# Hybrid attention/gMLP layer: scores issued after the transposes, and a new spread of the filler matmuls

## The chip, the cores and the metric

One core of a Trainium2 chip runs the kernel. The metric is device microseconds (us) of one execution, and the figure quoted is the median of three runs.

## What is computed

A decoder layer over 512 tokens of width 1024, all in float32. `x` is projected to queries, three pairs of keys and values, gates, the two halves of a gMLP unit and 2048 merge gates. Attention has 8 heads of width 64 in 2 groups and three branches (compressed blocks, selected blocks, window). With 512 tokens every block is selected and the window covers everything, so the selected and the window branch are both plain causal attention over the 512 keys:

```python
s_s = jnp.einsum('bqgrd,bgqnkd->bgrqnk', qb, gk)      # branch "selected"
p_s = masked_softmax(s_s, m_s)
s_w = jnp.einsum('bqgrd,bkgd->bgrqk', qb, kw)         # branch "window"
p_w = masked_softmax(s_w, m_w)
out = gb[..., 0:1] * o_cmp + gb[..., 1:2] * o_sel + gb[..., 2:3] * o_win
...
merged = g_nsa * (o_nsa @ w_branch_nsa) + g_sgu * (o_sgu @ w_branch_sgu)
h = layer_norm(ALPHA * x + merged @ w_out)
ffn = (silu(h @ w_ffn_gate) * (h @ w_ffn_up)) @ w_ffn_down
out = layer_norm(ALPHA * h + ffn)
```

## The kernel before

Each float32 operand is split into a high and a low part in a faster matmul format (names ending in h and l), and a product is three matmuls (`mm3`, L1253) or two (`mm2`, L1261 and L1262). ScalarE (ACT) writes the high part by a copy, VectorE (DVE) the low part by a subtraction. Five engines run their own instruction lists, joined by semaphores; each list is written out by hand.

The attention stage is one loop of 51 steps that all engines follow, `for i in range(N_STEPS + 3)`. A step stands for one query tile `qt` of 128 tokens, one group `g`, one pair of heads `pr` and one branch `br`; `br` is the fastest index, so steps come in periods of three: branch 0 and 1 (the two causal softmaxes, called SOFT), branch 2 (compressed, whose probabilities are ready beforehand). The tiles come in the order 0, 1, 3, 2, twelve steps (four periods) each; a tile `qt` has 128*(qt+1) keys. The stages of one step are spread over later iterations:

- iteration i: scores S(i) on TensorE (PE), one bank per head; the masking and row minimum on DVE (L1077, "max" below), which frees the bank; the exponential on ACT (L779) for both heads.
- iteration i+1: DVE inverts the row sums, multiplies by the gate and scales head 0 (L1039 to L1043, "norm"); GpSimd (POOL, L573) scales head 1.
- iteration i+2: PE transposes the probabilities (T(i), L1265), ACT makes the high part `pth` (L605, "hi"), DVE the low part `ptl` (L887, "lo", `lo_prob`).
- iteration i+3: PE multiplies them with the values (PV(i)). After three branches ACT (`take_o`) and DVE take the sum out.

Between these PE does filler work: 96 pieces of the merge projection (`merge_piece`, three matmuls with 512 columns each). `FILL_AT[i]` says how many pieces are done before iteration i, worked out from `FILL_SHARE` (by tile, -1 for the last three iterations), `FILL_BRANCH` (by i modulo 3) and `FILL_FIRST` (pieces ahead of iteration 0). Every 16 pieces use up one weight block of 128x2048; the block for two units later is split in four parts of 512 columns, two parts in each of two iterations with i modulo 3 = 2 (`QUARTERS`); ACT makes the high part in that iteration (L771), DVE the low part (`lo_quarter`) one iteration later. ACT also copies each finished 8 pieces out (`take_merge`, L681). In iteration 2 DVE also weighs the compressed probabilities (`weigh_cmp`, L1024 to L1031).

The order inside an iteration before the change: PE: S(i), PV(i-3), T(i-2), filler. DVE: norm(i-1), max(i), weight parts, lo(i-2), `weigh_cmp`, output. ACT: hi(i-2), output, weight parts, exp(i), `take_merge`. Memory transfers are issued from the sync queue by the weight blocks' semaphores and are not touched.

Of the kernel before, what the change touches and what calls it, by code (L numbers as in the profile page):

```python
# [16 lines left out]
def build_layer(nc, T):  # L17
# [54 lines left out]


    TILE_ORDER = (0, 1, 3, 2)
    FILL_SHARE = {0: 1.0, 1: 1.1, 2: 1.0, 3: 1.1, -1: 0.95}
    FILL_BRANCH = (2.75, 1.75, 2.2)
    FILL_FIRST = 3
    BIAS_COLS = 704


# [24 lines left out]
    with ExitStack() as ctx:  # L105
# [166 lines left out]
        def arrived(u):  # L272

            if u < U_FILL0:
                return u % 2, 32 * (u // 2)
            if u <= U_BRANCH:
                return 0, 32 * (U_FILL0 // 2 - 1) + 32 * (u - U_FILL0 + 1)
            return u % 2, 32 * (u // 2) + LATE[u % 2]
# [71 lines left out]
        def fills_done(i):  # L350

            return FILL_AT[i] // KD
# [237 lines left out]
        def _(act):  # L590
# [159 lines left out]
            for i in range(N_STEPS + 3):  # L750
                if 2 <= i < N_STEPS + 2:
                    a = i - 2
                    n = 2 * P * (STEPS[a][0] + 1)
                    if a >= 1 and PT_BANKS[a]:
                        act.wait_ge(pv_done, a)
                    for b in range(PT_BANKS[a]):
                        act.wait_ge(pt_done, PT_BEFORE[a] + b + 1)
                        w = min(512, n - 512 * b)
                        if STEPS[a][3] == 2:
                            hi(pch[:, :], ps[:, PT0, 0:P]).then_inc(pt_hi, 1)  # L760
                        else:
                            hi(pth[:, 512 * b:512 * b + w], ps[:, PT0 + b, 0:w]).then_inc(pt_hi, 1)
                if i >= 5 and i % 3 == 2:
                    take_o((i - 5) // 3)

                for u, quarter in QUARTERS[i]:
                    if quarter == 0:
                        act.wait_ge(w_arrived[0], arrived(u)[1])
                        act.wait_ge(w_used, u - 1)
                    part = slice(512 * quarter, 512 * quarter + 512)  # L770
                    last = act.copy(wh[:, u % 2, part], stage[0][:, part])  # L771
                    last.then_inc(quarter_hi if quarter < 3 else w_hi, 1)
                if i in SOFT:
                    a = SOFT[i]
                    n = P * (STEPS[i][0] + 1)
                    for hh in range(2):
                        p = prob[:, a % 2, hh, 0:n]
                        act.wait_ge(s_max, 2 * a + hh + 1)
                        act.activation(p, p, ACT.Exp, bias=nmax[:, a % 2, hh:hh + 1], scale=-1.0,  # L779
                                       accum_out=rsum[:, a % 2, hh:hh + 1]).then_inc(s_exp, 1)  # L780
                while f_out < fills_done(i + 1):
                    u = U_FILL0 + f_out // 2
                    take_merge(4 + f_out, u, f_out % 2 == 1)
                    f_out += 1


            for k in range(4):
# [83 lines left out]
        def _(dve):  # L871
# [195 lines left out]
            for i in range(N_STEPS + 3):  # L1067
                if i - 1 in SOFT:
                    norm_prob(i - 1)
                if i in SOFT:  # L1070
                    a = SOFT[i]
                    n = P * (STEPS[i][0] + 1)
                    if a >= 2:
                        dve.wait_ge(pt_done, PT_BEFORE[SOFT_STEPS[a - 2] + 1])
                    for hh in range(2):
                        dve.wait_ge(s_done, 2 * a + hh + 1)
                        dve.tensor_tensor_reduce(out=prob[:, a % 2, hh, 0:n], in0=ps[:, hh, 0:n], in1=mask[:, SEQ - n:SEQ],  # L1077
                                                 scale=1.0, scalar=-NEG, op0=ALU.add, op1=ALU.min,
                                                 accum_out=nmax[:, a % 2, hh:hh + 1]).then_inc(s_max, 1)
                if i >= 1:  # L1080
                    for u, quarter in QUARTERS[i - 1]:
                        lo_quarter(u, quarter)
                if 2 <= i < N_STEPS + 2:
                    lo_prob(i - 2)
                if i == 2:
                    weigh_cmp()
                if i >= 5 and i % 3 == 2:
                    w = (i - 5) // 3
                    qt, g, pr, _ = STEPS[3 * w]
                    r = slice(DH * g, DH * g + DH)  # L1090
                    dve.wait_ge(o_hi, 2 * w + 2)
                    lo(otop[r, 2 * pr:2 * pr + 2, :], ps[r, O0 + w % 2, 0:2 * P].rearrange("p (k t) -> p k t", k=2),
                       oth[r, 2 * pr:2 * pr + 2, P * qt:P * qt + P]).then_inc(o_top, 1)
                    if qt == TILE_ORDER[-1]:
                        dve.wait_ge(o_top, w + 1)
                        dve.tensor_tensor(otl[r, 2 * pr:2 * pr + 2, P * qt:P * qt + P], otop[r, 2 * pr:2 * pr + 2, :],
                                          obot[r, 2 * pr:2 * pr + 2, :], ALU.add).then_inc(o_end, 1)
            for u, quarter in QUARTERS[N_STEPS + 2]:
                lo_quarter(u, quarter)

# [150 lines left out]
        def _(pe):  # L1251
# [194 lines left out]

            fill(FILL_AT[0])
            for i in range(N_STEPS + 3):
                if i in SOFT:
                    qt, g, pr, br = STEPS[i]  # L1450
                    n = P * (qt + 1)
                    for hh in range(2):
                        if i == 0:
                            pe.wait_ge(sc_max, 1)
                        else:
                            pe.wait_ge(s_max, 2 * SOFT[i] - 1 + hh)
                        mm2(ps[:, hh, 0:n], q_t(g)[:, 2 * pr + hh, P * qt:P * qt + P], k_t(ath, br, g)[:, 0:n],
                            k_t(atl, br, g)[:, 0:n], True, True).then_inc(s_done, 1)
                if i >= 3:
                    a = i - 3  # L1460
                    qt, g, pr, br = STEPS[a]
                    w = a // 3
                    if br == 0 and w >= 2:
                        pe.wait_ge(o_top, w - 1)
                    out = ps[:, O0 + w % 2, 0:2 * P]
                    if br < 2:
                        if a == 0:
                            pe.wait_ge(vs_ok, 4)
                        for kt in range(qt + 1):
                            if kt % 2 == 0:  # L1470
                                pe.wait_ge(pt_lo, PT_BEFORE[a] + kt // 2 + 1)
                            c = slice(2 * P * kt, 2 * P * (kt + 1))
                            last = mm2(out, v_t[:, br, kt, g, :, :], pth[:, c], ptl[:, c],
                                       br == 0 and kt == 0, False)
                    else:
                        pe.wait_ge(pt_lo, PT_BEFORE[a] + PT_BANKS[a])
                        for hh in range(2):
                            last = mm2(out[:, P * hh:P * hh + P], vz[:, g, 2 * pr + hh, :, :], pch[:, :], pcl[:, :],
                                       False, hh == 1)
                    last.then_inc(pv_done, 1)  # L1480
                if 2 <= i < N_STEPS + 2:
                    a = i - 2
                    qt, g, pr, br = STEPS[a]
                    if a == 0:
                        pe.wait_ge(sgu_ok, 4)
                    if br < 2:
                        s = SOFT[a]
                        for b in range(PT_BANKS[a]):
                            for hh in range(2):
                                if b == 0:  # L1490
                                    pe.wait_ge(p_ok[hh], s + 1)
                                for kt in range(2 * b, min(2 * b + 2, qt + 1)):
                                    at = 2 * P * (kt % 2) + P * hh
                                    last = transpose(ps[:, PT0 + b, at:at + P], prob[:, s % 2, hh, P * kt:P * kt + P])
                            last.then_inc(pt_done, 1)
                    elif pr == 0:
                        if a == 2:
                            pe.wait_ge(pcmp_ok, 1)
                        transpose(ps[:, PT0, 0:P],
                                  pcmp[:, g, qt, :, :].rearrange("p k n -> p (k n)")).then_inc(pt_done, 1)  # L1500
                fill(FILL_AT[i + 1])


# [168 lines left out]
```

## Time and profile before

| what | us |
|---|---|
| runs (median; lowest to highest) | 764.06; 763.5 to 765.74 |
| the profiled execution's own time | 765.74 |
| its span, first to last instruction | 764.0 |
| PE busy in the span | 739.3 (97%) |
| DVE busy | 378.6 (50%) |
| ACT busy | 306.3 (40%) |
| POOL busy | 111.8 (15%) |
| chain that ended last, PE's share | 89% |

The attention loop lies between about 161 and 298 us of the span. A row of the timeline gives the start in us from the span's start, the duration, the engine, the line, the operation, what it writes and reads with the shapes, how many were merged (x8), and in brackets how long the engine was idle ahead of it and who released it. Durations of matmuls overlap, since they are pipelined: what a matmul costs is the distance from its start to the next start.

### The profile page before, as it was taken

To read this page: it belongs to the slowest core of one execution; us is meant where nothing else is said; L and a number is where in the kernel's file an instruction comes from. 1 tells how busy PE (TensorE), PEld (TensorE's weight loads), DVE (VectorE), ACT (ScalarE), POOL (GpSimd) and SP (SyncE) were. 2 spreads that over 40 slices of the span, in tenths; PEclk is the share of its full clock that TensorE was granted. 3 is DMA by queue.
4 is the path that set the end of the run, shared out by engine and by line. 5 is a ranking of instruction groups with operands and counts; after the bars stand their busy time and mean duration, and the time that the engine had idled before them with its cause. 6 is when DMAs were issued, how large, how long until landed. Compare 5 with 4: busy or idle time off the path is not lost.

```text
span 764.0 us, 9665 instructions
## 1 busy us (share of the span) xinstructions
PE 739.3 (97%) x3709; PEld 623.3 (82%) x3709; DVE 378.6 (50%) x649; ACT 306.3 (40%) x467; POOL 111.8 (15%) x134
## 2 busy tenths in 40 slices
PE   7999997989999999999999999999999999999995
PEld 5889886868888897888789888888888888888884
DVE  2423267786778785675783232223322242233575
ACT  3522277456667676522344133323321232122511
POOL 2507070402334331000020000000000000000011
PEclk9999999999999999999999999999999999999998
DMA  9424214210111203634502322333233312332202
GB/s 262 146 86 153 68 56 149 72 55 1 56 56 56 56 1 104 227 110 163 169 24 73 125 91 73 110 110 105 63 106 110 110 59 107 111 110 71 94 28 82
DMA packets 57167, 72.73 MB, mean 95 GB/s; under 512 B 3856, under 2 KB 44336, under 8 KB 57136
## 3 DMA queue, kind: packets, MB, share of 16 engines
q1 hardware_dynamic: 57136, 72.32, 29.5%
q8 instruction: 20, 0.33, 0.2%
q14 instruction: 11, 0.09, 0.0%
HBM read 70.21 MB, written 2.10 MB: 95 GB/s over the span
## 4 chain that ended last, share of the span: by engine, by line
PE 89%; DVE 5%; issue 3%; ACT 2%; DMA 1%; POOL 0%; POOLq 0%; SPq 0%; ACTq 0%; DVEq 0%
PE ps L1253 79%; PE ps L1265 4%; PE ps L1261 3%; PE ps L1262 3%; DVE prob L1077 1%; DMA arena<-in_x 1%; DVE ptl L887 1%; DVE stat L1137 0%; POOL y L585 0%; ACT prob L779 0%; DVE atl L931 0%; DVE arena L1016 0%; DVE y L1162 0%; DVE wl L887 0%; DVE wl L877 0%
## 5 line engine op out<-in xcount | busy, mean ns | idle before, releaser
L877 DVE TENSOR_TENSOR wl<-stage,wh 128x2048 fp32r<-128x2048 f32 (+1 forms) x49 | 111.6, 2277 | 206.7 <-ACT wh L602 177.5
L1253 PE MATMUL ps<-wh,xh 128*128 128x512 f32 (+1 forms) x384 | 149.2, 388 | 0.0
L1253 PE MATMUL ps<-wh,xl 128*128 128x512 f32 (+1 forms) x384 | 147.4, 384 | 0.0
L1253 PE MATMUL ps<-wl,xh 128*128 128x512 f32 (+1 forms) x384 | 147.4, 384 | 0.0
L1253 PE MATMUL ps<-ath,wh 128*128 128x512 f32 (+1 forms) x384 | 146.2, 381 | 0.0
L1253 PE MATMUL ps<-atl,wh 128*128 128x512 f32 (+1 forms) x384 | 146.1, 380 | 0.0
L1253 PE MATMUL ps<-ath,wl 128*128 128x512 f32 (+1 forms) x384 | 146.1, 380 | 0.0
L602 ACT CAST wh<-stage 128x2048 fp32r<-128x2048 f32 x37 | 70.5, 1906 | 166.1 <-PE ps L1253 166.1
L1253 PEld LDWEIGHTS ps<-wh,xl 128*128 128x128 f32 x384 | 72.7, 189 | 14.1
L1253 PEld LDWEIGHTS ps<-wh,xh 128*128 128x128 f32 x384 | 72.7, 189 | 13.7 <-DVE wl L877 0.3
L1253 PEld LDWEIGHTS ps<-wl,xh 128*128 128x128 f32 x384 | 72.8, 190 | 13.5
L1253 PEld LDWEIGHTS ps<-ath,wl 128*128 128x128 f32 x384 | 72.2, 188 | 13.8
L1253 PEld LDWEIGHTS ps<-atl,wh 128*128 128x128 f32 x384 | 72.2, 188 | 13.7
L1253 PEld LDWEIGHTS ps<-ath,wh 128*128 128x128 f32 x384 | 72.2, 188 | 13.5
L585 POOL TENSOR_TENSOR y<-y,lnb 128x320 f32<-128x320 f32 x8 | 12.6, 1574 | 456.3 <-DVE y L1162 456.3
L1253 PE MATMUL ps<-xh,wh 128*128 128x512 f32 x128 | 54.7, 427 | 0.0
L573 POOL TENSOR_SCALAR prob<-prob,rinv 128x128 f32<-128x128 f32 (+3 forms) x32 | 40.9, 1277 | 93.6 <-DVE rinv L1040 93.6
L1253 PE MATMUL ps<-xh,wl 128*128 128x512 f32 x128 | 50.8, 397 | 0.0
L1253 PE MATMUL ps<-xl,wh 128*128 128x512 f32 x128 | 50.6, 395 | 0.0
L842 ACT ACTIVATE hid_sg<-ps 128x512 f32<-128x512 f32 x22 | 13.2, 598 | 75.2 <-PE ps L1253 75.2
L1216 DVE TENSOR_TENSOR fact<-hid_sg,ps 128x512 f32 (+1 forms) x22 | 15.1, 687 | 56.4 <-PE ps L1253 56.4
L779 ACT ACTIVATE prob<-prob,nmax 128x128 f32<-128x128 f32 (+3 forms) x64 | 35.5, 559 | 13.4 <-DVE nmax L1077 13.3
(236 smaller groups left out, 1036.2 us busy)
## 6 DMA issues: line engine op xcount, KB each, us to landing
stage<-in_w_in SPq DMA_DIRECT2D x28, 512.0 KB, 4.5
stage<-in_w_ffn_gate SPq DMA_DIRECT2D x22, 512.0 KB, 4.6
stage<-in_w_ffn_up SPq DMA_DIRECT2D x22, 512.0 KB, 4.5
stage<-in_w_ffn_down SPq DMA_DIRECT2D x22, 512.0 KB, 3.9
stage<-in_w_out SPq DMA_DIRECT2D x8, 512.0 KB, 4.6
arena<-in_x SPq DMA_DIRECT2D x8, 256.0 KB, 5.5
stage<-in_w_in SPq DMA_DIRECT2D x8, 256.0 KB, 5.8
stage<-in_w_branch_nsa SPq DMA_DIRECT2D x4, 512.0 KB, 7.1
```

The source lines that it names most:

```text
L573: pool.tensor_scalar(prob[:, a % 2, 1, 0:n], prob[:, a % 2, 1, 0:n], rinv[:, a % 2, 1:2], None, ALU.mult).then_inc(p_ok[1], 1)
L585: pool.tensor_tensor(y[:, m, BIAS_COLS:D], y[:, m, BIAS_COLS:D], lnb[:, ln, BIAS_COLS:D], ALU.add).then_inc(h_ok[1], 1)
L602: act.copy(wh[:, slot, :], stage[slot][:, :]).then_inc(w_hi, 1)
L779: act.activation(p, p, ACT.Exp, bias=nmax[:, a % 2, hh:hh + 1], scale=-1.0, accum_out=rsum[:, a % 2, hh:hh + 1]).then_inc(s_exp, 1)
L842: act.activation(hid_sg[:, f, :], ps[:, f, :], ACT.Silu).then_inc(silu_ok, 1)
L877: dve.tensor_tensor(wl[:, slot, 0:n], stage[slot][:, 0:n], wh[:, slot, 0:n].bitcast(fp32), ALU.subtract).then_inc(w_lo, 1)
L887: return dve.tensor_tensor(dst, src, h.bitcast(fp32), ALU.subtract)
L1216: dve.tensor_tensor(fact[:, ds(2 * i + f, 1), :], hid_sg[:, f:f + 1, :], ps[:, 2 + f:3 + f, :], ALU.mult).then_inc(fact_ok, 1)
L1253: return pe.matmul(out, (sh, sh, sl)[i], (mh, ml, mh)[i], start=start and i == 0, stop=stop and i == 2)
L1261: pe.matmul(out, stationary, mh, start=start, stop=False)
L1262: return pe.matmul(out, stationary, ml, start=False, stop=stop)
L1265: return pe.transpose(out, in_, ident[0:k, 0:k])
```

## The change

On PE the block with the scores S(i) moves behind PV(i-3) and T(i-2), just ahead of the filler. On DVE `lo_prob(i-2)` moves ahead of max(i), and the weight parts move to the end of the iteration. On ACT exp(i) moves to directly behind hi(i-2), then come output and `take_merge`, and the weight parts are last. The filler is spread anew: 6 instead of 3 pieces ahead of iteration 0, more in tile 0 and fewer in tile 3, and more in iterations with i modulo 3 = 2. Worked out from the formulas, pieces per iteration of each period (before -> after):

```text
tile 0: (2,2,1)(2,2,1)(3,1,2)(2,1,2) -> (2,1,3)(2,1,3)(2,2,2)(3,1,3)
tile 1: (2,2,2)(2,2,1)(3,1,2)(3,1,2) -> (2,0,3)(2,1,2)(2,1,3)(2,1,2)
tile 3: (2,2,2)(2,2,2)(2,1,2)(3,1,2) -> (2,1,2)(2,0,3)(1,1,3)(1,1,2)
tile 2: (2,2,1)(2,2,2)(2,1,2)(2,1,2) -> (2,1,2)(2,1,3)(1,1,3)(1,1,3)
last three iterations: 2,1,2 -> 1,1,2
iterations with weight parts: 8 11 17 20 26 29 32 35 41 44 -> 5 8 14 17 23 26 32 35 41 44
```

```diff
--- before.py
+++ after.py
@@ -72,9 +72,9 @@
 
 
     TILE_ORDER = (0, 1, 3, 2)
-    FILL_SHARE = {0: 1.0, 1: 1.1, 2: 1.0, 3: 1.1, -1: 0.95}
-    FILL_BRANCH = (2.75, 1.75, 2.2)
-    FILL_FIRST = 3
+    FILL_SHARE = {0: 1.15, 1: 1.0, 2: 0.95, 3: 0.9, -1: 0.8}
+    FILL_BRANCH = (2.0, 1.0, 2.7)
+    FILL_FIRST = 6
     BIAS_COLS = 704
 
 
@@ -760,16 +760,6 @@
                             hi(pch[:, :], ps[:, PT0, 0:P]).then_inc(pt_hi, 1)
                         else:
                             hi(pth[:, 512 * b:512 * b + w], ps[:, PT0 + b, 0:w]).then_inc(pt_hi, 1)
-                if i >= 5 and i % 3 == 2:
-                    take_o((i - 5) // 3)
-
-                for u, quarter in QUARTERS[i]:
-                    if quarter == 0:
-                        act.wait_ge(w_arrived[0], arrived(u)[1])
-                        act.wait_ge(w_used, u - 1)
-                    part = slice(512 * quarter, 512 * quarter + 512)
-                    last = act.copy(wh[:, u % 2, part], stage[0][:, part])
-                    last.then_inc(quarter_hi if quarter < 3 else w_hi, 1)
                 if i in SOFT:
                     a = SOFT[i]
                     n = P * (STEPS[i][0] + 1)
@@ -778,10 +768,20 @@
                         act.wait_ge(s_max, 2 * a + hh + 1)
                         act.activation(p, p, ACT.Exp, bias=nmax[:, a % 2, hh:hh + 1], scale=-1.0,
                                        accum_out=rsum[:, a % 2, hh:hh + 1]).then_inc(s_exp, 1)
+                if i >= 5 and i % 3 == 2:
+                    take_o((i - 5) // 3)
+
                 while f_out < fills_done(i + 1):
                     u = U_FILL0 + f_out // 2
                     take_merge(4 + f_out, u, f_out % 2 == 1)
                     f_out += 1
+                for u, quarter in QUARTERS[i]:
+                    if quarter == 0:
+                        act.wait_ge(w_arrived[0], arrived(u)[1])
+                        act.wait_ge(w_used, u - 1)
+                    part = slice(512 * quarter, 512 * quarter + 512)
+                    last = act.copy(wh[:, u % 2, part], stage[0][:, part])
+                    last.then_inc(quarter_hi if quarter < 3 else w_hi, 1)
 
 
             for k in range(4):
@@ -1067,6 +1067,8 @@
             for i in range(N_STEPS + 3):
                 if i - 1 in SOFT:
                     norm_prob(i - 1)
+                if 2 <= i < N_STEPS + 2:
+                    lo_prob(i - 2)
                 if i in SOFT:
                     a = SOFT[i]
                     n = P * (STEPS[i][0] + 1)
@@ -1077,11 +1079,6 @@
                         dve.tensor_tensor_reduce(out=prob[:, a % 2, hh, 0:n], in0=ps[:, hh, 0:n], in1=mask[:, SEQ - n:SEQ],
                                                  scale=1.0, scalar=-NEG, op0=ALU.add, op1=ALU.min,
                                                  accum_out=nmax[:, a % 2, hh:hh + 1]).then_inc(s_max, 1)
-                if i >= 1:
-                    for u, quarter in QUARTERS[i - 1]:
-                        lo_quarter(u, quarter)
-                if 2 <= i < N_STEPS + 2:
-                    lo_prob(i - 2)
                 if i == 2:
                     weigh_cmp()
                 if i >= 5 and i % 3 == 2:
@@ -1095,6 +1092,9 @@
                         dve.wait_ge(o_top, w + 1)
                         dve.tensor_tensor(otl[r, 2 * pr:2 * pr + 2, P * qt:P * qt + P], otop[r, 2 * pr:2 * pr + 2, :],
                                           obot[r, 2 * pr:2 * pr + 2, :], ALU.add).then_inc(o_end, 1)
+                if i >= 1:
+                    for u, quarter in QUARTERS[i - 1]:
+                        lo_quarter(u, quarter)
             for u, quarter in QUARTERS[N_STEPS + 2]:
                 lo_quarter(u, quarter)
 
@@ -1446,16 +1446,6 @@
 
             fill(FILL_AT[0])
             for i in range(N_STEPS + 3):
-                if i in SOFT:
-                    qt, g, pr, br = STEPS[i]
-                    n = P * (qt + 1)
-                    for hh in range(2):
-                        if i == 0:
-                            pe.wait_ge(sc_max, 1)
-                        else:
-                            pe.wait_ge(s_max, 2 * SOFT[i] - 1 + hh)
-                        mm2(ps[:, hh, 0:n], q_t(g)[:, 2 * pr + hh, P * qt:P * qt + P], k_t(ath, br, g)[:, 0:n],
-                            k_t(atl, br, g)[:, 0:n], True, True).then_inc(s_done, 1)
                 if i >= 3:
                     a = i - 3
                     qt, g, pr, br = STEPS[a]
@@ -1498,6 +1488,16 @@
                             pe.wait_ge(pcmp_ok, 1)
                         transpose(ps[:, PT0, 0:P],
                                   pcmp[:, g, qt, :, :].rearrange("p k n -> p (k n)")).then_inc(pt_done, 1)
+                if i in SOFT:
+                    qt, g, pr, br = STEPS[i]
+                    n = P * (qt + 1)
+                    for hh in range(2):
+                        if i == 0:
+                            pe.wait_ge(sc_max, 1)
+                        else:
+                            pe.wait_ge(s_max, 2 * SOFT[i] - 1 + hh)
+                        mm2(ps[:, hh, 0:n], q_t(g)[:, 2 * pr + hh, P * qt:P * qt + P], k_t(ath, br, g)[:, 0:n],
+                            k_t(atl, br, g)[:, 0:n], True, True).then_inc(s_done, 1)
                 fill(FILL_AT[i + 1])
 
 
```

## Rows read from the trace of the kernel before

**Rows 1.** The chain that ended last, right behind the loop: start, us, what.

```profile
300.90 65.33 PE ps L1253 x288
```

**Rows 2.** Waits between 168 and 299 us: total, times, longest.

```profile
PEld ps L1261 <- DVE pcl L887: 2.5, 5, 0.9
```

**Rows 3.** Timeline of the loop's start, iterations 0 to 4.

```profile
163.63 0.33 PE L1261 MATMUL ps<-ath 128*128 128x128 f32 x1 [0.65 <-DVE nmax L1077]
...
167.58 0.36 PE L1261 MATMUL ps<-pth,vs 128*128 128x256 f32 x1 [0.36 <-DVE ptl L887]
...
169.63 1.23 DVE L1031 TENSOR_TENSOR pcmp<-pcmp,arena 128x1024 f32<-128x1024 f32 x1
...
171.12 0.33 PE L1261 MATMUL ps<-ath 128*128 128x128 f32 x1 [1.45 <-DVE nmax L1077]
```

**Rows 4.** Windows: busy us (x instructions) of PE, PEld, DVE, ACT, POOL; PE clock; DMA.

```profile
170.00:180.00 10.00, 8.88 (x44) 7.75 (x45) 5.78 (x28) 4.59 (x18) 2.09 (x3) 0.83 0.01 2
```

**Rows 5.** Timeline of tile 3 (512 keys), all engines.

```profile
232.14 0.17 DVE L1039 RECIPROCAL rinv<-rsum 128x2 f32<-128x2 f32 x1 [0.27 <-ACT prob L779]
...
232.94 0.68 DVE L1077 CUSTOM_DVE_ANT_0 prob<-ps,arena 128x512 f32<-128x512 f32 x1
...
233.67 0.73 ACT L779 ACTIVATE prob<-prob,nmax 128x512 f32<-128x512 f32 x1
...
235.00 1.06 PE L1265 MATMUL ps<-ident,prob 128*128 128x128 f32 x8
...
235.22 0.17 DVE L1039 RECIPROCAL rinv<-rsum 128x2 f32<-128x2 f32 x1 [0.78 <-ACT prob L779]
...
235.68 1.86 POOL L573 TENSOR_SCALAR prob<-prob,rinv 128x512 f32<-128x512 f32 x1 [1.22 <-DVE rinv L1040]
235.72 1.08 ACT L605 CAST pth<-ps 128x512 fp32r<-128x512 f32 x2
...
236.34 1.29 DVE L887 TENSOR_TENSOR ptl<-ps,pth 128x512 fp32r<-128x512 f32 x2 [0.23 <-ACT pth L605]
...
238.22 0.28 PE L1261 MATMUL ps<-pth,vs 128*128 128x256 f32 x1
...
239.17 1.04 PE L1265 MATMUL ps<-ident,prob 128*128 128x128 f32 x8
...
240.82 0.74 ACT L779 ACTIVATE prob<-prob,nmax 128x512 f32<-128x512 f32 x1
...
244.40 1.22 PE L1265 MATMUL ps<-ident,prob 128*128 128x128 f32 x8
```

**Rows 6.** Timeline of tile 1 (256 keys), DVE, ACT and PE.

```profile
202.85 0.69 DVE L887 TENSOR_TENSOR ptl<-ps,pth 128x512 fp32r<-128x512 f32 x1 [0.71 <-ACT pth L605]
...
203.69 0.36 PE L1261 MATMUL ps<-pth,vs 128*128 128x256 f32 x1 [0.38 <-DVE ptl L887]
...
204.24 0.60 PE L1265 MATMUL ps<-ident,prob 128*128 128x128 f32 x4
...
207.29 0.42 DVE L1077 CUSTOM_DVE_ANT_0 prob<-ps,arena 128x256 f32<-128x256 f32 x1
...
207.76 0.51 ACT L779 ACTIVATE prob<-prob,nmax 128x256 f32<-128x256 f32 x1 [1.25 <-DVE nmax L1077]
...
208.89 0.17 DVE L1039 RECIPROCAL rinv<-rsum 128x2 f32<-128x2 f32 x1 [0.82 <-ACT prob L779]
...
211.58 0.60 PE L1265 MATMUL ps<-ident,prob 128*128 128x128 f32 x4
```

**Rows 7.** Timeline, PE: transposes of branch 0, one period apart, in tiles 0 and 2.

```profile
181.27 0.40 PE L1265 MATMUL ps<-ident,prob 128*128 128x128 f32 x2
...
187.37 0.41 PE L1265 MATMUL ps<-ident,prob 128*128 128x128 f32 x2
...
273.03 0.84 PE L1265 MATMUL ps<-ident,prob 128*128 128x128 f32 x6
...
281.08 0.86 PE L1265 MATMUL ps<-ident,prob 128*128 128x128 f32 x6
```

## The prediction

> **What bounds the kernel now.** I read the page's busy table first: PE is busy 97% of the span, every other engine half of it or less, and the chain that ended last is PE for 89%. Then the chain in order of time: behind the loop it is one unbroken run of matmuls, 65.33 us for 288 [rows 1], so 0.227 us a matmul of 512 columns and 0.69 us (with its start) a filler piece of three. Then the loop itself, the only stretch that the change touches. The view of waits has almost nothing for PE: the largest entry of the settled part is five weight loads of the compressed PV that waited for `pcl`, 2.5 us in all [rows 2]. The timeline shows why: whatever ACT, DVE and POOL need, PE has filler to do meanwhile. The exception is the start [rows 3]: PE starts late by 0.65 us (max of S(0) held up on DVE), 0.36 us (PV(0) for lo(0)) and 1.45 us (S(4): DVE is in `weigh_cmp` until 169.63+1.23 = 170.86). Behind the last of them the windows give a mean clock of 0.83 over 10 us [rows 4], which is 3.4 us at 1.2 instead of 2.4 GHz and costs at most 1.7 us. So the loop is PE-bound, and as the diff adds and removes no instruction, the time can only move by PE's waits. The question is how much cover each wait keeps.
>
> **The chain that the new order makes.** Call iterations with i modulo 3 = 0, 1, 2 by 0, 1, 2 and follow the in-order lists of the new kernel. On DVE, lo(T1) now stands ahead of max(S0) in iteration 0. Max(S0) releases exp(S0); norm(S0) follows in iteration 1, then max(S1), exp(S1), norm(S1), and only then lo(T0) in iteration 2. That lo releases PV0 in the next iteration 0; PE issues T1 behind PV0; ACT's hi(T1) and again lo(T1) follow. Every link is either an order within one engine or a semaphore, so three iterations can't be shorter than the sum of the links, however little PE has to do. The prices:
>
> Tile 3 [rows 5]. Two lo take 1.29. Max start to exp start 232.94 to 233.67: 0.73. Exp start to the next inversion of row sums 233.67 to 235.22: 1.55. Inversion to max start 232.14 to 232.94: 0.80. T start to hi start 235.00 to 235.72: 0.72. Hi start to lo start 235.72 to 236.34: 0.62. PV 238.22 to 239.17: 0.95. From lo to PV, the second lo must be there when PE is through the first half (0.48 us): 1.29 + 0.15 - 0.48 = 0.96, where 0.15 is from tile 1: lo ends at 202.85 + 0.69 = 203.54, PE starts 203.69 [rows 6]. Sum: 1.29 + 0.73 + 1.55 + 0.80 + 0.73 + 1.55 + 0.80 + 0.96 + 0.95 + 0.72 + 0.62 = 10.70. lo(T2), 128 columns in every second period, adds at least its share of the 1.29 (1024 columns), 0.16, so 0.1 on average: 10.8.
>
> Against it PE's own work: the old period from T0 to T0 is 235.00 to 244.40 = 9.40 with 5 pieces [rows 5], so 5.95 without filler. The new kernel has 19 pieces in tile 3 (23 before): 4 x 5.95 + 19 x 0.69 = 36.9 against 4 x 10.8 = 43.2. PE waits 6.3.
>
> The same chain in the old order explains why nothing was seen: there hi(T1), not lo(T1), stands ahead of exp(S0), and max(S0) is done long before. From T1 at 239.17 to exp at 240.82 is 1.65 [rows 5], then 1.55 + 0.80 + 0.73 + 1.55 + 0.80 + 0.96 + 0.95 = 7.34, together 9.0, under PE's 9.4 to 10.1. The move of lo(T1) and max(S0) behind it is what adds 1.8 us.
>
> Tile 1 [rows 6]. One lo 0.69; max to exp 207.29 to 207.76: 0.47; exp to inversion 207.76 to 208.89: 1.13; 0.80 as above; lo start to PV start 202.85 to 203.69: 0.84; PV 0.48; 0.72 and 0.62 as above. Sum 0.69 + 2 x (0.47 + 1.13 + 0.80) + 0.84 + 0.48 + 0.72 + 0.62 = 8.15, with lo(T2) 8.25. PE: T1 to T1 204.24 to 211.58 = 7.34 with 6 pieces, 3.2 without. New: 4 x 3.2 + 21 x 0.69 = 27.3 against 33.0: PE waits 5.7.
>
> Tile 2 lies midway in keys, so I take the middle of the two chains, 9.5. PE: 273.03 to 281.08 = 8.05 with 5 pieces [rows 7], 4.6 without; 4 x 4.6 + 21 x 0.69 = 32.9 against 38.0: 5.1.
>
> Tile 0: the same step down gives a chain of 6.8; PE 181.27 to 187.37 = 6.10 with 5 pieces [rows 7], 2.65 without, and now 6 or 7 pieces: 6.8 and more. No wait; this is what the spread towards tile 0 buys, and the price of it is that tiles 1 and 3 have 6 pieces less to hide in.
>
> **The smaller edits.** Weight parts on DVE: two take about 1.3 and sit between max(S0) and the inversion. Max start plus two max (1.2) plus 1.3 is 2.5, the inversion is due at 0.73 + 1.55 = 2.28: +0.22, eight times in tiles 1 to 3: 1.8. On ACT they come last in iteration 2; hi(T1) behind them is due just as ACT is free: 0. They are ready two or more iterations before their unit of filler starts (unit 16 is split in iterations 5 and 8, used from 12; the last in 41 and 44, used behind the loop), and so are the transfers that they release: 0, and with that cover gone one iteration, 2 to 3 us, once. POOL's route: lo(T1), max, exp, then 235.22 to 235.68 and 1.86 more on POOL [rows 5], puts head 1 of T0 at 7.3 us behind T1; with 3 pieces behind T0 the period is 7.3 + 0.7 + 2.07 + 0.95 = 11.0, in two periods of tile 3: +0.4. Where tiles meet, the first period still has a shorter chain: -0.7. In the drain one piece less covers T to PV: +0.7. The last take-out behind iteration 50 keeps its two pieces: 0.
>
> **What goes away.** Late waits of the old order: 2.5 [rows 2]. At the start, three more pieces (2.07 us) stand ahead of S(0), so the first wait [rows 3] is filled. Then `weigh_cmp` still blocks DVE. Now lo(1) is behind it, so PE stops at PV(1) instead of S(4), about 1.65 us, and 0.3 and 0.7 follow at S(4) and PV(2). PE has done 5 more pieces (3.45 us) by iteration 6 while being there 1.3 us later than before: a gain of 2.2 if the clock stays up, 0.5 if it drops as in [rows 4]. I take 1.3. Bounds of this term: 0.5 to 4 (all waits and the slow stretch gone).
>
> **Sum.** 6.3 + 5.7 + 5.1 + 1.8 + 0.4 - 0.7 + 0.7 = 19.3; less 2.5, less 1.3: +15.5. The profiled execution took 765.74 with a span of 764.0 and 1.7 around it, so it would be 781; the runs' median, 764.06, is 1.7 lower, and I forecast 779.5.
>
> **Rivals.**
> (a) The chain closes only in part: 12 periods with some 10 handovers each; if each is 0.04 shorter than its row, the sum loses 5 and the result is 774. If in tile 1 or 2 a link that I took from a mixed row is hidden, 5 more: 769. For it: the links were read where PE was never late, so some starts may have been idle time of the follower; against it: the max, exp and norm links each show the releaser in brackets.
> (b) Faster. If the chain were below PE's work in all tiles (at most 9.25 in tile 3, 6.8 in tile 1), there would be no new waits: the 2.5 of old ones go because iteration 2 now has three pieces behind T0 and S1 stands between T2 and its PV, and the start gains 2.2 to 4: 765.7 - 2.5 - 2.2 = 761 on the profiled execution, 759 on the median. This needs lo(T1) to cost the chain nothing, and it decides at 1.5 us per period; I find no link of that size that could be missing.
> (c) Slower still. PE now pauses in each period, up to 1.4 us at head 1 of T0 or at PV0. The old trace has a stretch at half clock right behind a pause of 1.45 us [rows 3, 4]. If every second or third period drew such a stretch, up to 1.7 us each, partly inside waits that exist anyway, +3 to +7: 782 to 786. The Trainium skill (TensorE: Matmul & The Clock Gate, section A second HAM failure mode: psum-queue depth-cycling) says that frequent short pauses between groups of matmuls make the clock go down and up and cost rate; this rival is what that rule would do here, and by it the time would be about 784; the trace agrees once in the loop, behind its longest pause.
> (d) The order changes nothing (a wait moved from one place to another of the same size): within 2 us of 764. It would need the chain at about PE's work.
>
> **Chances.** Forecast, chain as priced, 774 to 783: 0.50. (a) 767 to 774: 0.17. (c) above 783: 0.11. (d) 0.10. (b) 0.12. This case can tell a change from none at about 0.3%, 2.3 us. Faster by more than that: 0.12; within: 0.07; slower: 0.81. Range 766 to 786; the forecast's own is 774 to 783.
>
> **What would show it.** In the new trace, tile 3 takes periods of 10.7 to 11 us from T0 to T0 and tile 1 about 8.2, whatever the number of pieces; PE idles for `ptl` ahead of L1261 and for POOL's `prob` ahead of L1265; max in iteration 0 starts straight behind lo(T1); the stretch from 299 to the end keeps its 465 us. I am wrong if PE shows no waits in tiles 1 to 3, if the periods follow the pieces, or if the waits sit on weights (`wl`, `wh`).

## The result, and the profile after

The changed kernel takes 775.92 us (median of four runs, 775.38 to 776.63) against 763.83 for the kernel before in the same comparison: a ratio of 1.0153, 95% interval 1.0134 to 1.0173. The change makes the kernel 12 us slower. The forecast was 779.5, with a range of 766 to 786.

The profiled execution took 777.12 us. Busy times of its page, engine by engine:

```profile
span 775.4 us, 9665 instructions
PE 741.6 (96%) x3709; PEld 620.7 (80%) x3709; DVE 376.8 (49%) x649; ACT 306.2 (39%) x467; POOL 112.1 (14%) x134
...
PE 81%; DVE 8%; ACT 5%; issue 3%; POOL 1%; DMA 1%; POOLq 0%; SPq 0%; ACTq 0%; DVEq 0%
```

The same instructions do the same work; only the chain that ended last (third line) has changed hands: PE's share fell from 89% to 81%, DVE, ACT and POOL hold the difference. Where the time lies is seen at the end of the loop, at the transposes of `arena`. Kernel before, timeline:

```profile
298.96 1.94 PE L1265 MATMUL ps<-ident,arena 128*128 128x128 f32 x16 [0.42 <-DVE otl L1096]
```

Kernel after, timeline:

```profile
310.31 1.94 PE L1265 MATMUL ps<-ident,arena 128*128 128x128 f32 x16 [0.41 <-DVE otl L1093]
```

Kernel after, view by windows (length, then busy time and count of PE, PEld, DVE, ACT and POOL, then the mean granted clock, DMA share and GB/s), from there to the end:

```profile
310.30:775.40 465.10, 453.06 (x2112) 378.92 (x2112) 194.19 (x217) 143.01 (x123) 12.60 (x8) 0.99 0.31 104
```

The loop ends 11.35 us later, the span is 11.4 longer, and the 465 us behind the loop are unchanged. Waits of the loop, kernel after (total, times, longest):

```profile
PEld ps L1261 <- DVE pcl L887: 7.5, 8, 1.2
PEld ps L1265 <- POOL prob L573: 6.9, 10, 1.2
PE ps L1265 <- POOL prob L573: 4.5, 8, 1.0
PE ps L1261 <- DVE pcl L887: 3.9, 7, 0.8
...
PE ps L1261 <- DVE ptl L887: 2.5, 6, 0.6
```

Before, the largest was 2.5 us at `pcl` [rows 2]. These are waits of weight loads (PEld). They need not hold the matmuls up: the matmuls, whose rows begin with PE, lost 0.4 us for `pcl` before and 3.9 after. Kernel before:

```profile
PE ps L1261 <- DVE pcl L887: 0.4, 1, 0.4
```

One period of tile 3, all engines, from the transposes T1 to the next T1:

```profile
233.01 1.03 PE L1265 MATMUL ps<-ident,prob 128*128 128x128 f32 x8
...
233.70 1.07 ACT L605 CAST pth<-ps 128x512 fp32r<-128x512 f32 x2
...
233.80 0.48 PE L1261 MATMUL ps<-ath 128*128 128x512 f32 x1
...
234.32 1.29 DVE L887 TENSOR_TENSOR ptl<-ps,pth 128x512 fp32r<-128x512 f32 x2 [1.49 <-ACT pth L605]
...
235.53 0.68 DVE L1079 CUSTOM_DVE_ANT_0 prob<-ps,arena 128x512 f32<-128x512 f32 x1
...
236.25 0.72 ACT L769 ACTIVATE prob<-prob,nmax 128x512 f32<-128x512 f32 x1 [1.48 <-DVE nmax L1079]
...
236.74 1.29 DVE L887 TENSOR_TENSOR wl<-stage,wh 128x512 fp32r<-128x512 f32 x2
...
237.95 0.16 DVE L1039 RECIPROCAL rinv<-rsum 128x2 f32<-128x2 f32 x1
...
238.40 1.85 POOL L573 TENSOR_SCALAR prob<-prob,rinv 128x512 f32<-128x512 f32 x1 [4.21 <-DVE rinv L1040]
...
239.08 0.33 PE L1261 MATMUL ps<-pch,vz 128*128 128x128 f32 x1 [0.75 <-DVE pcl L887]
...
239.58 0.41 PE L1265 MATMUL ps<-ident,prob 128*128 128x128 f32 x2
...
240.31 0.88 PE L1265 MATMUL ps<-ident,prob 128*128 128x128 f32 x6 [0.32 <-POOL prob L573]
...
243.08 0.28 PE L1261 MATMUL ps<-pth,vs 128*128 128x256 f32 x1
...
244.03 1.04 PE L1265 MATMUL ps<-ident,prob 128*128 128x128 f32 x8
```

Up to the inversion this is the prediction's chain, row by row: T1 at 233.01, hi 0.69 later, lo 0.62 later, and max(S0) only when lo(T1) is through, at 235.53, though S0 was issued at 233.80. ACT has been idle for 1.48 us when exp starts at 236.25. From the inversion on, this period goes by the side route that the prediction priced at 11.0: POOL's 1.85, head 1 of T0 at 240.31, three filler pieces, PV0, T1 again: 11.02 us. Against [rows 5]: there exp starts 1.65 behind T1 (239.17 to 240.82), here 3.24. The first T0 of tile 3 and the first of tile 2, kernel before and then kernel after:

```profile
224.77 1.06 PE L1265 MATMUL ps<-ident,prob 128*128 128x128 f32 x8
...
264.69 0.84 PE L1265 MATMUL ps<-ident,prob 128*128 128x128 f32 x6
```

```profile
228.15 0.44 PE L1265 MATMUL ps<-ident,prob 128*128 128x128 f32 x2
...
271.58 0.41 PE L1265 MATMUL ps<-ident,prob 128*128 128x128 f32 x2
```

228.15 to 271.58 is four periods, 10.86 us each; the chain was priced at 10.8. The kernel before took 224.77 to 264.69 for them, 9.98 each, with four more pieces in them.

All stretches of the loop, from T0 to T0, with the filler pieces between them; the last column counts a piece as 0.69 us, so it is what PE loses more by waits, and in the first row by its clock too:

| stretch | before, us (pieces) | after, us (pieces) | waits more |
|---|---|---|---|
| up to T0 of iteration 14 | ends 194.04 (28) | ends 194.74 (33) | -2.8 |
| to T0 of 26 (tile 1) | 30.73 (23) | 33.41 (22) | +3.4 |
| to T0 of 38 (tile 3) | 39.92 (23) | 43.43 (19) | +6.3 |
| to T0 of 47 (tile 2) | 25.33 (15) | 29.06 (15) | +3.7 |
| to the end | 8.94 (7) | 9.67 (7) | +0.7 |

### The profile page after: what moved, and what is told of

Read it like the earlier page. It is cut to its first block, busy times and chain, and to the rows that moved or that the text cites. A ratio compares the mean times of both kernels' runs of the same rounds, so it can differ in the third digit from the quotient of the medians.

```text
span 775.4 us, 9665 instructions
## 1 busy us (share of the span) xinstructions
PE 741.6 (96%) x3709; PEld 620.7 (80%) x3709; DVE 376.8 (49%) x649; ACT 306.2 (39%) x467; POOL 112.1 (14%) x134
## 4 chain that ended last, share of the span: by engine, by line
PE 81%; DVE 8%; ACT 5%; issue 3%; POOL 1%; DMA 1%; POOLq 0%; SPq 0%; ACTq 0%; DVEq 0%
PE ps L1253 75%; PE ps L1265 3%; DVE prob L1079 2%; ACT prob L769 2%; DVE wl L887 1%; DVE ptl L887 1%; ACT pth L605 1%; PE ps L1261 1%; POOL prob L573 1%; PE ps L1262 1%; DMA arena<-in_x 1%; DVE stat L1137 0%; ACT wh L783 0%; POOL y L585 0%; DVE rinv L1040 0%
## 5 line engine op out<-in xcount | busy, mean ns | idle before, releaser
L1253 PE MATMUL ps<-xh,wh 128*128 128x512 f32 x128 | 52.7, 412 | 0.0
```

The costliest lines, as they stand in the source:

```text
L1253: return pe.matmul(out, (sh, sh, sl)[i], (mh, ml, mh)[i], start=start and i == 0, stop=stop and i == 2)
```

## Experiments

**The order without the new spread.** The changed kernel with the old filler constants:

```diff
-    FILL_SHARE = {0: 1.15, 1: 1.0, 2: 0.95, 3: 0.9, -1: 0.8}
-    FILL_BRANCH = (2.0, 1.0, 2.7)
-    FILL_FIRST = 6
+    FILL_SHARE = {0: 1.0, 1: 1.1, 2: 1.0, 3: 1.1, -1: 0.95}
+    FILL_BRANCH = (2.75, 1.75, 2.2)
+    FILL_FIRST = 3
```

> The changed order with the old spread of the filler. Chain theory (lo(T1) ahead of max(S0) closes a chain of 10.8 us per period in tile 3, 8.3 in tile 1, 9.6 in tile 2, and the filler is hidden in PE's waits): tiles 1 to 3 take the same as in the changed kernel whatever the pieces (tile 3 about 43.3 us with 23 pieces against 43.4 with 19), the start loses the fill ahead of S(0) but also does five pieces less; total 776, between 774.5 and 778. Rival, the new spread is to blame (six pieces fewer where cover is needed): most of the loss goes, 766 to 769.

Measured: 774.89, ratio 1.0126 (1.0107 to 1.0145). Nearly all of the loss is in the order. T0 of tile 3 came at 225.50 and of tile 2 at 268.75: 43.25 us for tile 3 with 23 pieces, against 43.43 with 19. Four pieces, 2.8 us of PE's work, cost nothing there: in tile 3 PE is not the bound.

**The new spread without the order.** The kernel before with the new constants (the same lines, the other way).

> The old order with the new spread of the filler. Chain theory: the old chain is 9.0 us in tile 3, under PE's work of 9.2 with 19 pieces, so no period is stretched; the start gains about 2.7 (first wait and the half-clock stretch gone); with one or no piece behind S1 the compressed PV and head 1 of T0 wait a little more, +1 to +3 in all: 762 to 765. Rival, the new spread is to blame: 770 or more.

Measured: 768.22, ratio 1.0040 (1.0023 to 1.0056): slower by some 3 us where I expected none. Its waits:

```profile
PEld ps L1261 <- DVE pcl L887: 7.7, 8, 1.6
PE ps L1261 <- DVE pcl L887: 4.2, 6, 1.2
PEld ps L1265 <- POOL prob L573: 2.7, 4, 0.9
```

The start did gain (S(0) at 162.81 found its bank free), but with one or no piece behind the compressed transposes, the weight loads of the compressed PV waited for `pcl` in all eight periods that have such transposes, and the matmuls lost 4.2 us by it, against 0.4 us before. I had priced that, with the waits for head 1 of T0, at +1 to +3. The single excesses of order and spread, 1.26% and 0.40%, add up to 1.66%; together they measure 1.53%.

**DVE's swap alone.** The kernel before, with one move on DVE:

```diff
                 if i - 1 in SOFT:
                     norm_prob(i - 1)
+                if 2 <= i < N_STEPS + 2:
+                    lo_prob(i - 2)
                 if i in SOFT:
...
-                if 2 <= i < N_STEPS + 2:
-                    lo_prob(i - 2)
```

> The kernel before with only DVE's lo_prob moved ahead of max(i); PE still issues the scores first, the filler is the old one. Chain theory: the same chain closes without any change on PE, and the way over POOL gets longer still since S0 and PV0 stand between the filler and T1: 11.0 to 11.3 us per period in tile 3, 8.3 in tile 1; total 777, between 773 and 781. Rival, PE's order is to blame: within 2 us of 764.

Measured: 779.42, ratio 1.0184 (1.0163 to 1.0205). Two moved lines on DVE, with PE's order untouched, cost at least as much as the whole change (1.0153; the intervals just overlap), and more than all the new orders with the old spread (1.0126, intervals apart). PE, tile 3, timeline of that kernel:

```profile
237.29 0.50 PE L1261 MATMUL ps<-ath 128*128 128x512 f32 x1 [0.83 <-DVE nmax L1079]
...
248.75 0.51 PE L1261 MATMUL ps<-ath,atl 128*128 128x512 f32 x1 [0.83 <-DVE nmax L1079]
```

The late max(S0) now also holds the score bank, so the wait stands ahead of S1. This period takes 11.46 us (237.29 to 248.75); three of them, from T1 at 234.03 to T1 at 268.02, average 11.33, at the long end of the 11.0 to 11.3 that were expected.

**The swap undone.** The changed kernel with `lo_prob` moved back behind max(i), nothing else.

> The changed kernel with only DVE's lo_prob moved back behind max(i). Chain theory: max(S0) no longer waits for lo(T1); it starts when S0 is ready, 1.0 us earlier in tile 3 (1.6 instead of 2.6 us behind T1), 1.1 in tile 1: each of 12 periods gets 0.8 to 1.0 shorter until PE's own work binds, total 766, between 764 and 769. Rival, PE's order (scores issued late) is to blame: under 3 us come back, 773 or more.

Measured: 778.25, ratio 1.0178 (1.0152 to 1.0205). This is a plain miss: nothing of the 10 us came back (the changed kernel's 1.0153 lies within this interval, so a further loss is not shown either). Its waits:

```profile
PEld ps L1261 <- DVE ptl L887: 10.4, 12, 1.5
...
PE ps L1261 <- DVE ptl L887: 5.7, 10, 1.1
PE ps L1261 <- DVE pcl L887: 4.3, 6, 1.6
```

I had followed max(S0) and left out who waits for the lo that now stands behind it. With the scores issued late, max(S0) starts late and lo(T1) behind it later still; PV1 waits for lo(T1), and S1 is now issued behind PV1. So PE's move closes a chain of its own.

**PE's order alone.** The kernel before with only the block of the scores moved behind PV and the transposes on PE:

```diff
             for i in range(N_STEPS + 3):
-                if i in SOFT:
-                    ... scores of step i
                 if i >= 3:
                     ... PV of step i - 3
                 if 2 <= i < N_STEPS + 2:
                     ... transposes of step i - 2
+                if i in SOFT:
+                    ... scores of step i
                 fill(FILL_AT[i + 1])
```

> The kernel before with only PE's order changed (scores behind PV and the transposes); DVE still takes max before lo, the filler is the old one. Theory after the run with lo moved back: late scores close a second chain. lo(T1) waits behind max(S0), PV1 waits for lo(T1), S1 is issued behind PV1, and max(S1), exp, norm, lo(T0), PV0 follow: T1, then S0's first head and max start 1.6 us later, two max 1.2, two lo 1.3, PV1 0.95, half of S1 0.65, max to exp 0.73, exp 1.55, norm 0.8, lo to PV0 0.95, PV0 0.95 = 10.7 us per period in tile 3. Total 776, between 773 and 779; waits of L1261 for ptl. Rival, PE's order alone is harmless and only lo ahead of max costs: 763 to 766.

Measured: 783.21, ratio 1.0243 (1.0224 to 1.0261): the slowest of all, 4 us above the top of my range, with the wait where the new theory puts it:

```profile
238.07 0.39 PE L1261 MATMUL ps<-pth,vs 128*128 128x256 f32 x1 [1.48 <-DVE ptl L887]
...
250.27 0.39 PE L1261 MATMUL ps<-pth,vs 128*128 128x256 f32 x1 [1.46 <-DVE ptl L887]
```

DVE in the same kernel, ahead of that last row:

```profile
247.72 0.69 DVE L1077 CUSTOM_DVE_ANT_0 prob<-ps,arena 128x512 f32<-128x512 f32 x1
...
248.33 1.29 DVE L887 TENSOR_TENSOR wl<-stage,wh 128x512 fp32r<-128x512 f32 x2
...
249.53 1.28 DVE L887 TENSOR_TENSOR ptl<-ps,pth 128x512 fp32r<-128x512 f32 x2
```

One period is 238.07 to 250.27 = 12.2, not 10.7. Of the 1.5 us by which my sum is short, the rows place 1.2: DVE has no idle time from max(S0) to lo(T1), and the two weight parts (`wl`, 248.33 to 249.53), which my sum left out, stand between them. No run takes them out of this kernel, so the size rests on the trace alone. So each half of the change alone is worse than the orders together (1.0243 and 1.0184 against 1.0126 with the same old spread): moving lo forward on DVE is the fitting answer to moving the scores back on PE, it only doesn't get back to the old pair.

**Is lo(T1) a link?** The same cut in both kernels:

```diff
                     part = slice(512 * b, min(512 * b + 512, n))
+                    if STEPS[a][3] == 1:
+                        part = slice(512 * b, 512 * b + 8)
```

> The changed kernel, but lo of branch 1 (lo(T1)) subtracts only 8 of every 512 columns, so the low parts of these probabilities are left out. Chain theory: lo(T1) is a link, so each period loses about 1.1 us in tile 3, 0.5 in tile 1, 0.8 in tile 2, until PE's own work binds: 8 to 10 us come back, total 767, between 765 and 770. Rival, the waits come from PE's order or from POOL and DVE's lo is only work beside it: under 3 us come back, 773 or more.

> Control: the same cut (lo of branch 1 subtracts 8 of every 512 columns) in the kernel before. Chain theory: there lo(T1) stands behind max(S0) and runs beside exp(S0), off the chain: within 1 us of the kernel before. Rival, DVE's load as such sets the pace: 3 us or more faster, as in the changed kernel.

Measured: the changed kernel falls to 768.73, ratio to the kernel before 1.0056 (1.0036 to 1.0077), so 7.2 us come back. The kernel before, cut alike, takes 763.38, ratio 0.9988 (0.9977 to 0.9999): under 1 us. The same DVE work is worth 7 us in one order and nearly nothing in the other. This is the pair that separates "DVE has too much to do" from "this instruction stands in the chain". In the cut kernel tile 3 took 224.55 to 265.78, 41.2 instead of 43.4. That is 0.55 us a period, half of the 1.1 that I expected there: the short lo(T1) still has to wait for the second half of hi(T1), so exp(S0) starts 2.65 us behind T1 (239.41 to 242.06) instead of 3.24, and T0 still waits for POOL:

```profile
235.69 0.87 PE L1267 MATMUL ps<-ident,prob 128*128 128x128 f32 x6 [0.33 <-POOL prob L573]
```

**Is POOL the bound?** In the changed kernel POOL's scaling is cut to 8 columns:

```diff
-                    pool.tensor_scalar(prob[:, a % 2, 1, 0:n], prob[:, a % 2, 1, 0:n], ...
+                    pool.tensor_scalar(prob[:, a % 2, 1, 0:8], prob[:, a % 2, 1, 0:8], ...
```

> The changed kernel, but POOL scales only 8 columns of head 1, so the scaling of that head is left out. In the changed kernel's trace the longest waits are at head 1 of T0, for POOL (up to 1.2 us between starts). Chain theory: the way over DVE (10.8 us in tile 3, 8.25 in tile 1) is nearly as long as the way over POOL (11.0 with three pieces behind T0); take POOL away and PE waits for ptl at PV0 instead: 1 to 3 us faster than the changed kernel, 773 to 775. Rival, POOL is the bound: the waits at T0 (0.6 to 1.2 us, some eight of them) go without replacement, 768 or less.

Measured: 775.31, ratio 1.0141 (1.0117 to 1.0165), against 1.0153 for the changed kernel: 0.6 us less by the medians, below the 1 to 3 us that I expected, and with intervals that overlap, so no gain is shown. Its waits:

```profile
PE ps L1261 <- DVE ptl L887: 6.2, 10, 1.3
PE ps L1261 <- DVE pcl L887: 3.8, 7, 0.8
```

The 4.5 us at `prob` for POOL are gone and the wait for `ptl` rose to 6.2, from 2.0 in the same window (168 to 300 us) of the changed kernel. The longest of PE's waits in the list was not the only bound; a parallel way of nearly the same length took its place.

**The small moves.** The kernel before with ACT's new order and DVE's weight parts last; then with DVE's parts alone:

```diff
-                if i >= 1:
-                    for u, quarter in QUARTERS[i - 1]:
-                        lo_quarter(u, quarter)
                 if 2 <= i < N_STEPS + 2:
                     lo_prob(i - 2)
                 ... weigh_cmp, output
+                if i >= 1:
+                    for u, quarter in QUARTERS[i - 1]:
+                        lo_quarter(u, quarter)
```

> The kernel before with only the small moves: ACT takes exp ahead of output and weight parts, DVE does the weight parts at the end of the iteration; PE's order, DVE's lo behind max and the old filler stay. Chain theory: in the iterations with weight parts (i modulo 3 = 2) there is no exp, so ACT's move changes little; DVE's parts now stand behind lo(T1) instead of ahead of it, beside exp(S0): within 1.5 us of the kernel before, 762.5 to 765.5. Rival, these moves carry a share of the 12 us: 766 or more.

> The kernel before with only DVE's weight parts moved to the end of the iteration; ACT keeps its order. The run with both small moves was 3.4 us slower than the kernel before at the same granted clock, against my expectation of none. Theory now: behind lo(T1) the two parts (1.2 us) end 0.5 us after exp(S0), so the inversion, max(S1) and lo(T2) are late and the compressed PV waits; ahead of lo(T1) they ran while ACT made the high part. All of it is DVE's move: 766 to 767.5 (2.5 to 4 us slower). Rival, ACT's move (weight parts behind take_merge, so later for DVE) is the cause: within 1 us of the kernel before.

Measured: 769.44, ratio 1.0062 (1.0043 to 1.0082) with both, 768.92, ratio 1.0057 (1.0036 to 1.0077) with DVE's parts alone. I had expected nothing from the first; the second is as slow within the intervals, so the loss of some 4 us comes with DVE's part of the move. DVE, tile 3, kernel with the parts alone:

```profile
229.90 1.28 DVE L887 TENSOR_TENSOR wl<-stage,wh 128x512 fp32r<-128x512 f32 x2
231.10 0.16 DVE L1039 RECIPROCAL rinv<-rsum 128x2 f32<-128x2 f32 x1
...
233.11 0.29 DVE L887 TENSOR_TENSOR pcl<-ps,pch 128x128 fp32r<-128x128 f32 x1
```

The inversion starts in the moment the weight parts are through, with no idle time noted ahead of it: it was ready and queued. In the kernel before the parts ran while ACT made the high part of T1, and the inversion waited for exp [rows 5, first row]. `pcl` is late with it, and PE waits 2.5 us for it in five periods, against 0.4 us in one before.

**Can the start's gain be had alone?** The new kernel's one gain is the start. The kernel before with pieces moved, first five, then also three as cover for the compressed PV:

```diff
+        MOVE = {-1: 3, 3: 2, 6: -1, 18: -1, 21: -1, 33: -1, 45: -1}
+        FILL_AT = [f + sum(n for at, n in MOVE.items() if at < i) for i, f in enumerate(FILL_AT)]
```

> The kernel before with five of its 96 filler pieces moved early: three more ahead of iteration 0, two more in iteration 3 where DVE is in weigh_cmp, one fewer each in iterations 6, 18, 21, 33 and 45. If the start's waits (0.8 and 1.6 us between starts) and the half-clock stretch behind them (1.2) are what the new spread gained, they go and nothing comes back later, since every period keeps 5 pieces: 3 to 3.6 us faster, 760.5. Rival, the pieces are missed later as in the run with the new spread: within 1 us of the kernel before.

> The kernel before with early filler as in the run with five pieces moved, and in addition one piece more in iterations 10, 22 and 34 (behind the compressed transposes, where PE waited 0.2, 0.4 and 0.6 us between starts for pcl) taken from 13, 25 and 41. If the cover is what was missing there, those waits go and nothing replaces them: 1 us faster than that run, 762.4. Rival, each piece is missed where it was taken: the same as that run, 763.4.

Measured: 763.42, ratio 0.9987 (0.9976 to 0.9998), and 763.44, ratio 0.9990 (0.9979 to 1.0002). The waits at the start went from the trace, but only about 1 us came back, not 3.5, and that by a margin that the first interval just supports; the cover brought nothing more. The rival was half right, as waits came back later. With five pieces moved, matmuls wait in the loop for

```profile
PE ps L1263 <- DVE ptl L889: 1.6, 4, 0.5
...
PE ps L1263 <- DVE pcl L889: 1.1, 3, 0.5
```

where the kernel before has 2.1 for `nmax`, 0.7 for `ptl` and 0.4 for `pcl`: 2.7 instead of 3.2 us. The other part of the gain that I had counted on, the half-clock stretch, is taken up in the last section.

## Why the prediction was right, and where it was off

**That the loop turns from PE-bound to chain-bound.** Right, and for the reason given. PE's order alone, DVE's swap alone and both together all show chains, and the pieces stop mattering in tile 3.

**The chain's length.** Right. Inside a tile the cleanest measure is from T1 to T1: 11.02, 10.91 and 10.93 us in tile 3 (priced 10.8, and 11.0 over POOL), 8.17 on average in tile 1 (8.25), 9.59 in tile 2 (9.5). From T0 to T0 the periods of tile 3 seem to alternate, 11.43 and 10.19 for the first two (T0 at 228.15, 239.58, 249.77), but only the first head of T0 does that: it comes late where PE has waited for `pcl`. The second head, which waits for POOL, and T1 keep the pace:

```profile
254.94 1.04 PE L1265 MATMUL ps<-ident,prob 128*128 128x128 f32 x8
...
265.87 1.04 PE L1265 MATMUL ps<-ident,prob 128*128 128x128 f32 x8
```

**The sum was 4.1 us too high on the span** (+15.5 against +11.35). Two terms of the sum were mis-sized. The tiles: I counted 6.4 + 7.4 + 5.5 with the weight parts and the POOL route, less 0.7 for the borders and 2.5 for old waits, 16.1; measured are 3.4 + 6.3 + 3.7 = 13.4. The chains being about right, most of the error is on PE's side of the comparison. The kernel before took 30.73 us for tile 1 where my 4 x 3.2 + 23 x 0.69 gives 28.7, as the last periods of a tile already carry the scores of the larger tile; it took 25.33 for three periods of tile 2 where 3 x 4.6 + 15 x 0.69 gives 24.2; and tile 2 has three full periods between its first and last T0, where I counted four, 1.3 us too many. The kernel after took 1.0 us less than I had priced for the three stretches, most of it in tile 3. Together that is some 5.5 of the 5.9 us between 19.3 and 13.4, where I had allowed 3.2. The 2.5 us in that allowance were misread: they are waits of weight loads, and the matmuls lost 0.4.

The start: I took -1.3 between 0.5 and 4; it was -2.8 in the profiled executions. The last section shows that 1.8 of this is the half-clock stretch that the profiled execution of the kernel before happened to have; against an execution without it the start gained 1.0. Kernel after, view by windows, to compare with [rows 4]:

```profile
170.00:180.00 10.00, 9.10 (x53) 7.33 (x52) 6.87 (x29) 5.62 (x20) 1.40 (x2) 1.00 0.00 0
```

And its timeline in the same stretch, PE:

```profile
171.80 0.39 PE L1261 MATMUL ps<-pth,vs 128*128 128x256 f32 x1 [0.62 <-DVE ptl L887]
```

The clock stays at 2.4 GHz, and PE stops at PV(1), as placed, but for 0.62 us and not 1.65.

**"Late waits of the old order go: 2.5."** Wrong step. The waits for `pcl` grew, from 2.5 to 7.5 us by the weight loads and from 0.4 to 3.9 by the matmuls. My reason was that S1 stands between T2 and its PV. The two runs that take order and spread apart show that the spread is what made them grow: with the new order and the old spread the matmuls lose

```profile
PE ps L1261 <- DVE pcl L887: 0.6, 2, 0.3
```

and with the old order and the new spread 4.2. The new spread leaves one or no piece behind T2, and S1 alone doesn't cover the way over ACT and DVE. In the total of the changed kernel it did little harm, as its period was set by the chain anyway.

**The weight parts, priced at 0.22 us each time.** About right in the new order (the inversion starts at 237.95, 0.17 us after exp ended at 237.59 + 0.19; without parts the trace has 0.03) and wrong as a general price: in the old order the same move costs some 4 us in all (ratio 1.0057).

**Rivals.** (a), a chain slightly shorter than its links, was not it: the chain was as long as priced. (b) and (d) are ruled out by the time and by the waits. (c), half-clock stretches in the loop's periods, did not happen: the profiled execution has none in the loop, and the clock over the execution is 0.994. The clock of the stretch from 160 to 310.3 us is 1.00, with PE pausing in nearly every period. The rule of the Trainium skill that I had weighed (TensorE: Matmul & The Clock Gate, section A second HAM failure mode: psum-queue depth-cycling), by which frequent short pauses between groups of matmuls cost rate, is not borne out by this trace: its pauses in the tiles are of up to some 1 us each. Nor is it by the kernel with PE's order alone, whose matmuls wait twenty times for `ptl`, up to 1.6 us each, with a clock of 1.00 through the loop.

## What to carry to other kernels

Before moving a block in an in-order queue, write down the cycle through all engines (who waits for the moved block, and what that one is queued ahead of) and add it up for one period. If the cycle is longer than the bound engine's own work, the period is the cycle, and filler or load balance no longer matter, as in tile 3 here. Count everything that stands in the queue between two links: the weight parts left out of a sum cost 1.2 us a period in one order and next to nothing in another. Orders on two engines belong together: each half of this change alone cost more than both. And the largest entry in the list of waits need not be the bound; cut it in an experiment and see whether another takes its place.

## What the runs showed of the hardware

The half-clock stretch of [rows 4] isn't in every execution. Of the fourteen profiled executions, one of each kernel, two show such a stretch in the loop, both between 172 and 176 us: that of the kernel before (mean granted clock 0.993) and that of DVE's swap alone (0.992):

```profile
170.00:180.00 10.00, 8.22 (x40) 7.20 (x40) 5.57 (x24) 4.17 (x16) 1.39 (x2) 0.83 0.01 2
```

The other twelve have a clock of 1.00 through the loop and means of 0.994 and 0.995. Three of these twelve are the kernel before with a small edit and pause as it does (1.45 to 1.48 us for `nmax`, at 169.7 to 171.1 us), so the same pause is followed by half clock in one execution and not in another. One of them, the control with lo(T1) cut, shows what the stretch costs. Its loop starts at the same time as that of the kernel before (first max at 163.30 and 163.29 us), but its T0 of iteration 14 comes 1.8 us earlier. Kernel before, then control:

```profile
194.04 0.62 PE L1265 MATMUL ps<-ident,prob 128*128 128x128 f32 x4
```

```profile
192.25 0.62 PE L1267 MATMUL ps<-ident,prob 128*128 128x128 f32 x4
```

The executions without a profile fit that in part. Of 19 of the kernel before on one chip, the twelve with a mean granted clock of 0.995 took 762.39 to 764.11 us, the five at 0.991 to 0.992 took 765.39 to 766.41, and two at 0.993 took 763.89 and 764.40. A stretch of 3.4 us at 1.2 GHz lowers the mean over 764 us by 3.4 x 0.5 / 764 = 0.002. But on another chip fourteen executions at 0.993 took anything from 763.35 to 766.22, so the mean alone doesn't tell who had the stretch. That it comes and goes and moves the total by some 2 us is an inference, as only profiled executions show the place. Part of what I had hoped to gain by filling the start may be in that: the kernels with early filler, and the changed kernel, showed no execution below 0.993.
